# A decoder layer with 32 streamed experts: first unit taken last, gated unit in three products, last expert and final norm in halves

## The diff under test

1. `ahead` is multiplied last among the 8 chunks of expert 0. The fourth unit of expert 1 is loaded in two halves, each as soon as its slot is free.
2. The gated unit: 1 is added to the up half of `b_e1` once, on GpSimd; up is clamped to -6 to 8; ScalarE takes the sigmoid of the unclamped gate from PSUM, and VectorE clamps the sigmoid and the gate inside the two multiplications. VectorE has three operations where it had four.
3. The last expert is computed in two halves of the inner width, with its weights of the second product laid out to suit and three of its last units split in two transfers or put as one; it gathers nothing for a further expert, and the sum of the expert before is taken after its second chunk. The last group of four becomes straight code.
4. The final norm works by halves of 512 columns: the product with the gain row is taken ahead of the root, and the scaling and the addition are one operation. SyncE stores one half, ScalarE the other.
5. The gain row is spread before the experts, into another buffer.

```diff
+SIG_LIMIT = float(1.0 / (1.0 + np.exp(-ALPHA * LIMIT)))
...
-        g2_bc = z_k[:, 0:1024]
+        g2_bc = z_p[:, 0:1024]
...
                             continue
                         if first and n == MIXER_CHUNKS + 12:
                             load_ahead()
+                        if first and r == 1 and m == E1_CHUNKS - 2:
...
+                            for i, s in enumerate((landed[n % RING], first_half_unit)):
+                                sp.wait_ge(chunk_used, FIRST_USED + AHEAD + 1 + i)
+                                sp.dma_start(ring[:, n % RING + i, :], w_e1[r, m // 2][:, SLOT * i:SLOT * (i + 1)]).then_inc(s, 16)
+                            continue
...
                         unit = ring[:, n % RING:n % RING + 2, :].rearrange("p i n -> p (i n)")
...
+                        if last and r == UNROLL - 1 and m >= E1_CHUNKS - 2:
+                            if m < E1_CHUNKS:
+                                src = w_e1[EXPERTS - 1, m // 2].rearrange("p (c n) -> p c n", c=2)
+                            else:
+                                src = w_e2_last[(m - E1_CHUNKS) // 2]
+                            if m == E1_CHUNKS:
+                                sp.dma_start(ring[:, n % RING:n % RING + 2, :], src).then_inc(landed[n % RING], 16)
+                            else:
+                                sp.dma_start(ring[:, n % RING, :], src[:, 0]).then_inc(landed[n % RING], 16)
+                                sp.dma_start(ring[:, n % RING + 1, :], src[:, 1]).then_inc(last_e1 if m < E1_CHUNKS else last_e2, 16)
+                            continue
...
+            for t in range(TT):
...
+                sp.dma_start(out[0, t * P:(t + 1) * P, 0:512], fin[:, t, 0:512]).then_inc(out_stored, 16)
...
+            def last_expert():
...
+                pe.wait_ge(hsel_done, done + 1)
...
                     for b in range(2):
                         for c in range(2):
                             own = slice(EXPERTS * b, EXPERTS * (b + 1))
-                            pe.matmul(ps[64 * c:64 * (c + 1), 4 + b, :], bias_pick[own, :],
-                                      b_e1[own, 512 * c:512 * (c + 1)], start=True, stop=False,
+                            pe.matmul(ps[64 * c:64 * (c + 1), 4 + 2 * h + b, 0:256], bias_pick[own, :],
+                                      b_e1[own, 512 * c + 256 * h:512 * c + 256 * (h + 1)], start=True, stop=False,
                                       tile_position=(EXPERTS * b, 64 * c))
-                    for k in range(KT):
-                        if k == 0:
-                            pe.wait_ge(hsel_done, done + 1)
+                for k in range(KT):
+                    if k % 2 == 0:
+                        wait_expert_unit(pe, r, k, turn)
+                    elif k == KT - 1:
+                        pe.wait_ge(last_e1, 16)
+                    w = ring[:, expert_slot(r, k), :]
+                    for h in range(2):
+                        for b in range(2):
+                            for c in range(2):
+                                at = b * D + 512 * c + 256 * h
+                                mm = pe.matmul(ps[64 * c:64 * (c + 1), 4 + 2 * h + b, 0:256], hsel[:, k % 4, k // 4, :],
+                                               w[:, at:at + 256], start=False, stop=(k == KT - 1), tile_position=(0, 64 * c))
+                        if h:
+                            mm.then_inc(chunk_used, 1)
+                        elif k == KT - 1:
+                            mm.then_inc(e1_half, 1)
+                    if k == 1:
+                        combine()
...
+                def turn_half(h, bank):
+                    for i in range(2):
+                        mm = pe.transpose(ps[:, bank, i * P:(i + 1) * P], g_u[:, 256 * h + i:256 * h + i + 255:2], ident[:, :])
+                    return mm
+                pe.wait_ge(act_half, 1)
+                turn_half(0, 5).then_inc(act_half_ps, 1)
+                pe.wait_ge(act_t_a, done + 1)
+                for h in range(2):
+                    for c in range(2):
+                        m = E1_CHUNKS + 2 * h + c
+                        if c == 0:
+                            wait_expert_unit(pe, r, m, turn)
+                        elif h == 1:
+                            pe.wait_ge(last_e2, 16)
+                        if (h, c) == (1, 0):
+                            pe.wait_ge(act_t_d, done + 1)
+                        w = ring[:, expert_slot(r, m), :]
+                        for i in range(2):
+                            for half in range(2):
+                                mm = pe.matmul(ps[64 * half:64 * (half + 1), 4, :], act_t[:, 2 * h + i, c, :],
+                                               w[:, i * D + 512 * half:i * D + 512 * (half + 1)], start=(h + c + i == 0),
+                                               stop=(h + c + i == 3), tile_position=(0, 64 * half))
+                        mm.then_inc(chunk_used, 1)
+                        if (h, c) == (0, 0):
+                            pe.wait_ge(act_done, done + 1)
+                            turn_half(1, 6).then_inc(act_t_ps, 1)
+                            for t in range(TT):
+                                mm = pe.transpose(ps[:, 7, t * P:(t + 1) * P], scat[:, t].rearrange("p a s -> p (a s)"), ident[:, :])
+                            mm.then_inc(act_t_ps, 1)
+                pe.wait_ge(scat_t_done, done + 1)
...
+            def experts(turn, q, p, first=False, last=False):
...
+                    pe.wait_ge(hsel_done, done + 1)
+                    order = [*range(AHEAD, KT), *range(AHEAD)] if first and r == 0 else [*range(KT)]
+                    for k in order:
                         early = first and r == 0 and k < AHEAD
                         if early:
                             pe.wait_ge(ahead_landed, 16 * 2)
                         elif k % 2 == 0:
                             wait_expert_unit(pe, r, k, turn)
+                        if first and r == 1 and k == KT - 1:
+                            pe.wait_ge(first_half_unit, 16)
                         w = ahead[k] if early else ring[:, expert_slot(r, k), :]
                         for b in range(2):
                             for c in range(2):
                                 mm = pe.matmul(ps[64 * c:64 * (c + 1), 4 + b, :], hsel[:, k % 4, k // 4, :],
-                                               w[:, b * D + 512 * c:b * D + 512 * (c + 1)], start=False, stop=(k == KT - 1),
+                                               w[:, b * D + 512 * c:b * D + 512 * (c + 1)], start=False, stop=(k == order[-1]),
                                                tile_position=(0, 64 * c))
                         if not early:
                             mm.then_inc(chunk_used, 1)
+                        elif k == order[-1]:
+                            mm.then_inc(ahead_used, 1)
                     gather(done + 2)
                     pe.wait_ge(route_t_done, 1)
                     pe.wait_ge(o_done, done + 1)
                     combine()
...
+                    pe.wait_ge(up_done, done * 2 + 1)
                     for t in range(TT):
-                        mm = pe.transpose(ps[:, 4, t * P:(t + 1) * P], scat[:, t].rearrange("p a s -> p (a s)"), ident[:, :])
+                        mm = pe.transpose(ps[:, 5, t * P:(t + 1) * P], scat[:, t].rearrange("p a s -> p (a s)"), ident[:, :])
...
-                        mm = pe.transpose(ps[:, 6 - m // 2, m % 2 * P:(m % 2 + 1) * P], g_u[:, m:m + 509:4], ident[:, :])
+                        mm = pe.transpose(ps[:, 6 - 2 * (m // 2), m % 2 * P:(m % 2 + 1) * P], g_u[:, m:m + 509:4], ident[:, :])
...
+            def last_expert():
...
+                dve.wait_ge(e1_half, 1)
+                for h, up, at in ((0, up_half, 0), (1, up_done, 2 * done)):
+                    cols_h = slice(256 * h, 256 * (h + 1))
+                    if h:
+                        dve.wait_ge(chunk_used, used_before + E1_CHUNKS)
+                    dve.tensor_scalar(u_c[:, cols_h], ps[:, 5 + 2 * h, 0:256], 1.0 + LIMIT, 1.0 - LIMIT, ALU.min, ALU.max).then_inc(up, 1)
+                    if h:
+                        dve.wait_ge(sig_done, done + 1)
+                    else:
+                        dve.wait_ge(sig_half, 1)
+                    dve.wait_ge(up, at + 1)
+                    dve.scalar_tensor_tensor(u_c[:, cols_h], s_g[:, cols_h], SIG_LIMIT, u_c[:, cols_h], ALU.min,
+                                             ALU.mult).then_inc(up, 1)
+                    dve.wait_ge(up, at + 2)
+                    dve.scalar_tensor_tensor(g_u[:, cols_h], ps[:, 4 + 2 * h, 0:256], LIMIT, u_c[:, cols_h], ALU.min,
+                                             ALU.mult).then_inc(act_done if h else act_half, 1)
+                dve.wait_ge(act_t_ps, done * 2 + 1)
+                dve.tensor_copy(act_t[:, 2:4].rearrange("p a b c -> p (a b c)"), ps[:, 6, 0:T]).then_inc(act_t_d, 1)
```

(179 more changed lines are left out.)

34 lines of the change are left out of this document (22 added, 12 removed).

## The computation

```python
y = hybrid_mixer(rms_norm(x, g_pre_mix) * (1 + sc1) + sh1)   # x (256, 1024); attention, recurrence
x = x + gt1 * rms_norm(y, g_post_mix)
h = rms_norm(x, g_pre_ffn) * (1 + sc2) + sh2
logits = h @ w_router + b_router                       # 32 experts
top_v, top_i = top_k(logits, 4); top_w = softmax(top_v)
for e in range(32):                                    # for the tokens that picked e
    g, u = split(h[idx] @ w_e1[e] + b_e1[e])           # w_e1[e] (1024, 2048)
    g = minimum(g, 7.0)
    u = clip(u, -7.0, 7.0)
    act = g * sigmoid(1.702 * g) * (u + 1.0)
    y[idx] += (act @ w_e2[e] + b_e2[e]) * top_w        # w_e2[e] (1024, 1024)
x = x + gt2 * rms_norm(y, g_post_ffn)
```

## Where the time went without the edit

| what | before |
|---|---|
| time, median of 3 (lowest to highest) | 1183.74 us (1183.45 to 1183.87) |
| the profiled execution, its time and its span | 1184.32 us, 1182.6 us |
| TensorE matmuls busy | 1116.7 us, 94% |
| VectorE busy | 347.0 us, 29% |
| ScalarE busy | 171.9 us, 15% |
| moved by DMA | 462.23 MB, mean 391 GB/s |
| TensorE waiting for `ring<-in_w_e` at the first product | 41.5 us in 45 waits, longest 1.2 us |

### One profiled run, no edit

One profiled execution on the slowest core, in us unless ns is written; L12 is line 12 of the kernel. 1 busy time (PEld: TensorE's weight loads), 2 busy tenths in 40 slices (PEclk: granted clock), 3 DMA queues, 4 the chain that ended last, 5 costly groups with the idle time before them and its releaser, 6 DMA issues.

```text
span 1182.6 us, 13917 instructions
## 1 busy us (share of the span) xinstructions
PE 1116.7 (94%) x5479; PEld 495.0 (42%) x5479; DVE 347.0 (29%) x805; ACT 171.9 (15%) x391; POOL 21.1 (2%) x35
## 2 busy tenths in 40 slices
PE   7999999999999999999999999999999999999996
PEld 4788888453333333333333333333333333333332
DVE  2497578342221121121111111111111111111113
ACT  3146752220100000000000000000000000000002
POOL 1012000000000000000000000000000000000000
PEclk9999999999999999999999999999999999999999
DMA  9999944859999999999999999999999999999993
GB/s 332 377 377 353 384 152 178 299 188 412 427 430 426 426 429 427 428 428 430 427 428 430 427 427 430 428 427 430 428 427 430 429 427 429 430 427 428 430 428 163
DMA packets 65700, 462.23 MB, mean 391 GB/s; under 512 B 5450, under 2 KB 30466, under 8 KB 40965
## 3 DMA queue, kind: packets, MB, share of 16 engines
q1 hardware_dynamic: 62704, 456.16, 93.5%
q10 hardware_dynamic: 2965, 5.64, 1.4%
HBM read 460.72 MB, written 1.06 MB: 391 GB/s over the span
## 4 chain that ended last, share of the span: by engine, by line
PE 58%; DMA 36%; SPq 2%; DVE 2%; ACT 1%; issue 1%; DVEq 0%; ACTq 0%
DMA ring<-in_w_e 35%; PE ps L793 20%; PE ps L821 12%; PE ps L537 9%; PE ps L760 3%; PE ps L722 3%; PE ps L657 2%; PE ps L779 2%; SPq L323 1%; PE ps L473 1%; DMA ring<-in_w_in 1%; PE ps L753 1%; PE ps L810 1%; PE ps L806 1%; PE ps L535 1%
## 5 line engine op out<-in xcount | busy, mean ns | idle before, releaser
L793 PE MATMUL ps<-ring,z_attn 128*64 128x512 f32 x2032 | 453.0, 596 | 41.5 <-DMA ring<-in_w_e 41.5
L793 PEld LDWEIGHTS ps<-ring,z_attn 128*64 128x64 f32 x2032 | 139.2, 137 | 352.9 <-issue 266.9
L821 PE MATMUL ps<-ring,z_q 128*64 128x512 f32 x1024 | 226.8, 595 | 3.7 <-DVE z_q L1356 1.6
L821 PEld LDWEIGHTS ps<-ring,z_q 128*64 128x64 f32 x1024 | 82.1, 137 | 126.3 <-issue 120.1
L1680 ACT ACTIVATE z_attn<-z_attn 128x512 f32<-128x512 f32 x32 | 20.2, 630 | 769.3 <-DVE z_attn L1347 769.3
L537 PE MATMUL ps<-z_h,ring 128*128 128x256 f32 x544 | 120.3, 380 | 0.2 <-ACT z_c L1539 0.2
L537 PEld LDWEIGHTS ps<-z_h,ring 128*128 128x128 f32 x544 | 102.5, 190 | 15.4 <-issue 1.4
L1347 DVE TENSOR_SCALAR z_attn<-ps 128x512 f32<-128x512 f32 x32 | 22.1, 692 | 284.1 <-PE ps L793 284.1
L1359 DVE COPY z_q<-ps 128x512 f32<-128x512 f32 x32 | 22.1, 692 | 208.4 <-PE ps L821 208.4
L1342 DVE TENSOR_SCALAR z_q<-slot_no,rank,route_w 128x128 f32<-128x128 f32 x64 | 19.3, 344 | 182.4 <-PE ps L793 182.4
L760 PE MATMUL ps<-z_q 64*128 64x512 f32 x264 | 65.6, 615 | 0.8 <-DVE z_q L1359 0.8
(11 more groups left out here) (251 smaller groups left out, 652.4 us busy)
## 6 DMA issues: line engine op xcount, KB each, us to landing
ring<-in_w_e SPq DMA_DIRECT2D x191, 2048.0 KB, 32.9
ring<-in_w_in SPq DMA_DIRECT2D x18, 1024.0 KB, 12.1
ring<-in_w_ada SPq DMA_DIRECT2D x16, 1024.0 KB, 12.6
ring<-in_w_ada SPq DMA_DIRECT2D x16, 512.0 KB, 10.9
ring<-in_w_in SPq DMA_DIRECT2D x8, 512.0 KB, 12.4
ring<-in_w_out SPq DMA_DIRECT2D x4, 1024.0 KB, 17.2
z_attn<-in_x ACTq DMA_DIRECT2D x1, 1024.0 KB, 5.0
z_gate<-in_x ACTq DMA_DIRECT2D x1, 1024.0 KB, 4.8
```

What stands on the lines that cost most here:

```text
L793: mm = pe.matmul(ps[64 * c:64 * (c + 1), 4 + b, :], hsel[:, k % 4, k // 4, :], w[:, b * D + 512 * c:b * D + 512 * (c + 1)], start=False, s ...
L821: mm = pe.matmul(ps[64 * c:64 * (c + 1), 6, :], act_t[:, k % 4, k // 4, :], w[:, (k % 2) * D + 512 * c:(k % 2) * D + 512 * (c + 1)], start ...
```

## On the chip

The edit hardly moved the run time (-0.32%).

| | before | after |
|---|---|---|
| time, median (lowest to highest) | 1183.74 us (1182.74 to 1184.89), 9 runs | 1180.06 us (1179.67 to 1180.64), 9 runs |
| profiled execution, its time and span | 1184.32 us, 1182.6 us | 1180.54 us, 1178.8 us |

The ratio is 0.9968, with a 95% interval of 0.9960 to 0.9977: 3.7 us faster, forecast 4.3 us. The terms of that sum, though, do not have the sizes that the prediction gave them.

The account below looks back on a forecast made before the run. The prediction took the weight stream at 428 GB/s to bound the kernel from about 280 us on. Its terms, 3.0 + 0.8 + 0.2 + 0.3 = 4.3 us, gave 1179.4 us, range 1177.6 to 1181.8.

Parts of the forecast that it names:

- that sum: Whole kernel: second product 3.0, final norm 0.8, last store 0.2 and gain row's broadcast 0.3, together 4.3 us less.
- What bounds the kernel: From about 280 us on: the weight stream, with DMA engines full at 428 GB/s and TensorE sometimes waiting for 2 MB units.
- The shorter gate chain in the middle: Steady state: hidden behind the gather and the sums on TensorE, with the stream as bound anyway; gain 0.
- Taking the first unit last: Start of the experts: loads start some 3.5 to 5 us sooner, but the gain turns into a longer dip.
- the gain row's broadcast: Start: 0.5 MB leaves the stretch where the stream is full; gain 0 to 1 us, likeliest 0.3.
- the last expert in halves: Tail: its second product begins with its unit at 1159.6 and ends at 1167.6 against 1170.6; 3.0 us less.
- The 7.1 plus 0.9 us: Tail: length of the last expert's second product, 7.1 us, plus 0.9 us of transposes inside it.
- The final norm, 0.8 us and 0.2 for the stores: End: norm by halves takes about 8.1 us instead of 8.9, 0.8 less; a smaller last store perhaps 0.2 less.
- The rival: Tail: smaller pieces and straight code delay the stream 4 us or more, giving 1184.5 us; chance of within 0.2%: 0.10.

## Review

### Why the prediction was right in its total and wrong in its parts

The main cause of the outcome: the change takes three pieces of about equal size off the end, and not mainly the last expert's, as was forecast. Against the changed kernel at 1180.06 us, putting back the late broadcast of the gain row gave 1181.7 us (1.6 more), computing the last expert whole 1181.07 us (1.0), and the final norm and its stores in whole rows 1181.43 us (1.4); taking the dead buffers' unit first again gave 1179.8 us (0.3 less, which is within the spread). The four sum up to 3.8 us, and the change gave 3.7. The intervals of these ratios are about 0.1% wide to each side, 1.2 us. That each part costs time when it is undone is clearer than its size: of the ten runs of each of the three slower kernels at most one is as fast as the slowest of the changed kernel's nine (1180.64 us). Each size rests on one profiled execution as well, and such executions differ by some tenths at several places, so the sum of 3.8 us does not prove them.

- What bounds the kernel was right: weights at 428 GB/s from 520 to 1140 us in both kernels. The shorter gate chain in the middle was put at 0; VectorE is busy 107.02 instead of 119.42 us there, with TensorE and the stream unchanged, and no gain seen. In the last expert, too, the shorter chain gave nothing by itself: computed whole, with three operations, it has the same 5.05 us between its two products as before with four.
- Taking the first unit last was said to start the stream 3.5 to 5 us sooner and to give all of it back as a longer standstill. That is what happened: the stream went on at 256 us, 5 to 6 us sooner, with 303 GB/s at 256 to 262 us against 35 with the unit first, and then 11 GB/s at 274 to 277 us against 437.
- The first step that failed is the size of the gain row's broadcast: its move ahead of the experts was put at 0 to 1 us, likeliest 0.3, without a reason for less than the 1.2 us that 0.5 MB take at 428 GB/s. Before, the broadcast was issued at 353.6 us, behind the whole first group of experts, where the stream was full and nothing took it in. Issued at 244.2 us, its bytes move from 246 to 249 us, and the weights stand still until 256 us in any case (262 before). That puts the stream 1.1 to 1.4 us ahead at 300 us, with the difference in the mixer's end taken off and in either order of the first unit; with the broadcast late again 0.16 us is left. Put alone into the kernel before, the move gave 1182.97 against 1183.95 us (ratio interval 0.9981 to 1.0001).
- The second is the last expert in halves, put at 3.0 us. Its second product was to wait for its unit until 1159.6 us. It started at 1158.92, released by the copy of the first half's turned values: the chain over TensorE, VectorE and ScalarE bounded it, by a little (with the dead buffers' unit first again it was the weight unit, and the product started at 1159.00). Part of the 3.75 us by which the product ended sooner is the stream's lead of 1.4. With all else the same, halves against whole are worth 1.75 us at the end of the second product (10.40 against 12.15 us from the end of the first). The 7.1 plus 0.9 us for the product and its transposes was right (7.93).
- Missing altogether was what follows: behind the last expert's instructions TensorE's sequencer jumps over the code for further passes, in 3.92 us from 1164.3 us on. Before, the jump took 3.6 us and ended inside the second product and the copy, 0.5 us ahead of the last sum; now it ends after the copy, and the last sum starts 0.83 us behind the copy that it needs (0.52 and 0.29 us in two other profiles with the same last expert, where the jump took 3.51 and 3.37 us). Without the jump the gap was 0.14 us. That kernel took 1179.57 us, 0.5 us less, but what the gap costs in time is not shown: the profiled spans differ by 0.8 us, and all of it lies in the landing of the last store. So of the 1.75 us that the halves are worth at the end of the second product 1.0 us is left at the last sum, and 1.0 us in the medians (0.6 us between the profiled spans). The Trainium skill (Runtime: NRT & Kernel Launch, Instruction fetch mechanics) states that a taken branch whose target is outside the pages at hand has to wait for a fetch of its target; the trace agrees: in all seven kernels that had the jump it took 3.4 to 3.9 us, and a transfer of instructions of 16 KB ran inside it.
- The final norm, 0.8 us and 0.2 for the stores, was right in kind and low: from the last sum to the last addition it takes 6.98 instead of 8.14 us, and undoing it together with the smaller stores cost 1.4 us of time. In the changed kernel's profile the smaller store gave nothing: from the last addition to the end of the span it was 3.4 us, and 3.1 before. In three other profiles with the same stores it was 2.4 to 2.6 us.

The total was right by luck: two sizes that were too small (broadcast 0.3 for 1.0 to 1.6, norm and store 1.0 for 1.4) made up for one that was too large (last expert 3.0 for 1.0). The rival, a stream held up by 4 us or more by the smaller pieces of the last expert, had no part: in the changed kernel the last expert waited for no unit, and with the dead buffers' unit first again for 1.1 us.

### What to carry to other kernels

Where a stream of weights bounds a kernel, price every other transfer that runs beside it at the stream's rate: here 0.5 MB at 428 GB/s, 1.2 us, came back as 1.1 to 1.4 us of lead when it was moved ahead of a stretch in which the stream must stand still. Starting the stream sooner gave nothing, as the next free slot came no sooner. When the work behind the last byte is made shorter, look at what it used to hide, the sequencer's own work (a read of a register, a jump) included: it stands in no row of busy time.

### What was not expected of the hardware

- A jump over code that is not executed took TensorE's sequencer 3.37 to 3.92 us in the profiled executions, against 50 to 63 ns on the other three engines. A 16 KB transfer of instructions ran inside each of TensorE's; why the others' jumps needed so much less stays open.
- The mixer's and routing's end (the start of expert 0's first product), untouched by the change, came between 253.53 and 254.33 us in the profiled executions. A lead of the stream of less than about 0.8 us is not to be read without taking that off.
- The end behind the last addition, with the same last store of 256 KB, was 3.4 us in the changed kernel and with the late broadcast, and 2.4 to 2.6 us with the unit first, with the last expert whole and without further passes. The store itself landed later: 3.0 and 2.9 us behind its issue, against 2.1. The DMA rows from the last addition to the end (1175.4 to 1178.8 us) have in the changed kernel

```profile
q14 instruction: 1, 0.01, 0.6%
out<-z_lru ACTq DMA_DIRECT2D x1, 256.0 KB, 3.0
```

and without further passes

```profile
out<-z_lru ACTq DMA_DIRECT2D x1, 256.0 KB, 2.1
```

In the changed kernel 8 KB of instructions are moved from 1176.86 to 1177.17 us, and while the other packets of the store have ended by 1177.1, a row of eight follows one by one from 1177.17 to 1177.96 us. The kernel with the late broadcast shows the same; in none of the others does a transfer of instructions fall among the packets of the last store. So the eight packets probably waited behind the instructions. No run changed that alone, and these are single profiled executions, so the cause is not shown.
